# Splitting a weight slab inside the attention on ScalarE and VectorE in quarters, and starting the attention on the other banks

**Profile.** One profiled execution on the slowest core, in us unless ns is written; L12 is line 12 of the kernel. 1 busy time (PEld: TensorE's weight loads), 2 busy tenths in 40 slices (PEclk: granted clock), 3 DMA queues, 4 the chain that ended last, 5 costly groups with the idle time before them and its releaser, 6 DMA issues.

```text
span 1827.4 us, 23614 instructions
## 1 busy us (share of the span) xinstructions
PE 1787.4 (98%) x8864; PEld 1440.4 (79%) x8864; DVE 1207.9 (66%) x1768; ACT 713.5 (39%) x961; POOL 169.9 (9%) x44
## 2 busy tenths in 40 slices
PE   7999999999999999999999999999989999999998
PEld 7895788888887988688888888788656878888886
DVE  5357886886877545867886877863776454455556
ACT  5323442332433513353332332646776442222222
POOL 0000000000000000000000000000120234444442
PEclk9999999999999999999999999999999999999999
DMA  6330334333332242123334333253300212222221
GB/s 265 116 115 24 118 114 142 127 121 138 115 122 97 82 136 94 49 103 138 120 124 146 115 115 138 83 167 120 100 1 2 92 70 93 92 92 95 103 102 69
DMA packets 30992, 194.25 MB, mean 106 GB/s; under 512 B 5456, under 2 KB 5840, under 8 KB 8656
## 3 DMA queue, kind: packets, MB, share of 16 engines
q1 hardware_dynamic: 22752, 156.77, 24.7%
q10 hardware_dynamic: 8176, 36.58, 6.0%
HBM read 187.04 MB, written 2.11 MB: 104 GB/s over the span
## 4 chain that ended last, share of the span: by engine, by line
PE 89%; DVE 5%; issue 3%; ACT 2%; DMA 1%; POOL 0%; DVEq 0%; SPq 0%; ACTq 0%; PEldq 0%
PE ps L482 28%; PE ps L484 27%; PE ps L483 27%; PE ps L628 1%; PE ps L640 1%; DVE pb L2187 1%; PE ps L904 0%; PE ps L555 0%; PE ps L612 0%; PE ps L815 0%; DMA x<-in_xin 0%; DVE k L1806 0%; ACT wh L1061 0%; ACT pb L1469 0%; DMA raw<-in_weights 0%
## 5 line engine op out<-in xcount | busy, mean ns | idle before, releaser
L482 PE MATMUL ps<-xh,wh 128*128 128x512 f32 x1440 | 568.0, 394 | 15.0 <-DVE xl L1653 9.7
L484 PE MATMUL ps<-xh,wl 128*128 128x512 f32 x1440 | 561.3, 390 | 0.0
L483 PE MATMUL ps<-xl,wh 128*128 128x512 f32 x1440 | 561.1, 390 | 0.0
L1061 ACT ACTIVATE wh<-raw 128x2048 fp32r<-128x2048 f32 x144 | 275.4, 1914 | 457.2 <-DMA raw<-in_weights 452.7
L482 PEld LDWEIGHTS ps<-xh,wh 128*128 128x128 f32 x1440 | 270.8, 188 | 75.1 <-issue 17.1
L1700 DVE TENSOR_TENSOR wl<-raw,wh 128x2048 fp32r<-128x2048 f32 x109 | 249.1, 2286 | 112.7 <-ACT wh L1061 112.5
L484 PEld LDWEIGHTS ps<-xh,wl 128*128 128x128 f32 x1440 | 270.7, 188 | 57.0
L483 PEld LDWEIGHTS ps<-xl,wh 128*128 128x128 f32 x1440 | 270.9, 188 | 56.7 <-issue 1.9
L453 POOL TENSOR_TENSOR wl<-raw,wh 128x2048 fp32r<-128x2048 f32 x35 | 161.1, 4605 | 1616.7 <-ACT wh L1061 1616.7
L2262 DVE TENSOR_TENSOR ymix<-ymix,ps 128x512 f32<-128x512 f32 x112 | 74.3, 683 | 149.5 <-PE ps L484 144.8
L482 PE MATMUL ps<-wh,ah 128*128 128x512 f32 x432 | 170.9, 396 | 1.6 <-DVE al L1922 1.0
(11 more groups left out here) (289 smaller groups left out, 2212.7 us busy)
## 6 DMA issues: line engine op xcount, KB each, us to landing
raw<-in_weights SPq DMA_DIRECT2D x144, 1024.0 KB, 4.8
adab<-in_ada ACTq DMA_DIRECT2D x22, 1024.0 KB, 4.8
t<-in_cst ACTq DMA_DIRECT2D x1, 3200.0 KB, 10.3
turned<-q ACTq DMA_DIRECT2D x8, 256.0 KB, 4.1
turned<-k ACTq DMA_DIRECT2D x8, 256.0 KB, 4.2
adab_tail<-in_ada ACTq DMA_DIRECT2D x2, 1024.0 KB, 9.2
out_y<-x SPq DMA_DIRECT2D x8, 256.0 KB, 2.0
raw<-in_weights SPq DMA_DIRECT2D x2, 512.0 KB, 6.8
```

The lines of the kernel that those rows point to most:

```text
L482: pe.matmul(out, w_hi, m_hi, start=start, stop=False)
L483: pe.matmul(out, w_hi, m_lo, start=False, stop=False)
L484: return pe.matmul(out, w_lo, m_hi, start=False, stop=stop)
L1061: act.activation(wh[:, s, :], raw[:, s, :], ACT.Copy).then_inc(hi_made, 1)
```

**Old kernel.**

| | before |
|---|---|
| time, median of 3 | 1834.46 us (1830.84 to 1836.74) |
| profiled execution, its own time | 1829.21 us |
| span of the profiled execution | 1827.4 us |
| mean granted TensorE clock | 0.998 |
| TensorE matmul busy | 1787.4 us (98%) |
| VectorE busy | 1207.9 us (66%) |
| ScalarE busy | 713.5 us (39%) |
| GpSimd busy | 169.9 us (9%) |

**Task.**

```python
def hybrid_mixer(h, w_in, ...):
    z = h @ w_in
    g_rnn, x_rnn, q, k_c, v_c, k_s, v_s, k_w, v_w, gate_logits = jnp.split(z, splits, axis=-1)
    rnn = jax.nn.gelu(g_rnn) * rg_lru(causal_depthwise_conv(x_rnn, conv_w, conv_b), ...)
    att = nsa_attention(q, k_c, v_c, k_s, v_s, k_w, v_w, gate_logits, ...)
    y = jnp.concatenate([rms_norm_2(rnn, norm_rnn_out), rms_norm_2(att, norm_att_out)], axis=-1)
    return y @ w_out

# each branch of nsa_attention, for one query block
s = jnp.einsum('bgrqd,bgkd->bgrqk', qb, keys) - slopes * distance
s = jnp.where(visible, s, NEG)
o = jnp.einsum('bgrqk,bgkd->bgrqd', jax.nn.softmax(s, axis=-1), values)
out = gates[0] * o_c + gates[1] * o_s + gates[2] * o_w
```

**Change tried.**

`PIECED` is slab `WO2 + 2`, cut in 4 pieces of 512 columns. ScalarE makes the high pieces after units 3, 6, 7 and 8, VectorE the low pieces after units 10 to 13. The recurrent output's high parts move to after units 12, 14, 16 and 17, and their low parts go from GpSimd to VectorE, after units 14, 16, 18 and 19. Unit `U` takes the bank pair `(U + 1) % 2` in place of `U % 2`. The copies of `project(8)` are made one half at a time, the first one when the first half of the projection is done; a one-column `Exp` stands between them; unit 0's scores wait for the projection before (`project(7)`) alone. The two staging copies of the next round are made after `v` 4 and `v` 5 in place of both after `v` 4.

```diff
+PIECED = WO2 + 2
+PIECES = 4
+PIECE = SLABW // PIECES
+HIGH_AT = (3, 6, 7, 8)
+LOW_AT = (10, 11, 12, 13)
+RNN_HIGH_AT = (12, 14, 16, 17)
+RNN_LOW_AT = (14, 16, 18, 19)
...
-            for n in range(OWN, OWN + 3):
+            for n in range(OWN, PIECED):
                 low(n, n % RING)
-            for i in range(4):
-                pool.wait_ge(nh4_ready, i + 1)
-                pool.tensor_tensor(xl[:, i, :], gg[:, i, :], xh[:, i, :].bitcast(F32), ALU.subtract).then_inc(rnn_low, 1)
-            low(OWN + 3, (OWN + 3) % RING)
+            low(PIECED + 1, (PIECED + 1) % RING)
...
-            project(8, ms=(0,))
+            project(8, ms=(0,), half=half_done)
...
-                            last = pe.matmul(ps[:, 2 * (U % 2) + g, 0:w], tok, ksw[h, v // 4, 0:w], start=True, stop=True)
+                            last = pe.matmul(ps[:, 2 * ((U + 1) % 2) + g, 0:w], tok, ksw[h, v // 4, 0:w], start=True, stop=True)
...
+            pe.wait_ge(proj2_evac, 6)
+            scores(0)
             pe.wait_ge(proj2_evac, 7)
-            scores(0)
             scores(1)
...
             stage(0)
-            keep_projection(8)
+            act.wait_ge(half_done, LAYERS * W_OUT + 1)
+            keep_projection(8, (0,))
+            act.activation(soft[:, 3, 17:18], eps[:, :], ACT.Exp)
+            keep_projection(8, (1,))
             exps(0)
...
                 keep_turned(U)
-                if U == 3:
-                    after(PROJ[8])
-                if U in (5, 6, 7, 10):
-                    i = (5, 6, 7, 10).index(U)
+                if U in HIGH_AT:
+                    i = HIGH_AT.index(U)
+                    act.wait_ge(raw_loaded[PIECED % RING], PIECED // RING * 16 + 16)
+                    ins = act.activation(wh[:, PIECED % RING, i * PIECE:(i + 1) * PIECE], raw[:, PIECED % RING, i * PIECE:(i + 1) * PIECE],
+                                         ACT.Copy)
+                    if i == PIECES - 1:
+                        ins.then_inc(hi_made, 1)
+                if U in RNN_HIGH_AT:
+                    i = RNN_HIGH_AT.index(U)
                     act.wait_ge(nt4_ready, i + 1)
                     act.activation(xh[:, i, :], gg[:, i, :], ACT.Copy).then_inc(nh4_ready, 1)
-                if v == 4 and r < 3:
-                    stage(r + 1)
+                if v in (4, 5) and r < 3:
+                    stage(r + 1, (v - 4,))
...
                 weigh(U)
+                if U in LOW_AT:
+                    i = LOW_AT.index(U)
+                    dve.wait_ge(hi_made, PIECED + 1)
+                    part = slice(i * PIECE, (i + 1) * PIECE)
+                    ins = dve.tensor_tensor(wl[:, PIECED % RING, part], raw[:, PIECED % RING, part], wh[:, PIECED % RING, part].bitcast(F32),
+                                            ALU.subtract)
+                    if i == PIECES - 1:
+                        ins.then_inc(slab_split, 1)
+                if U in RNN_LOW_AT:
+                    i = RNN_LOW_AT.index(U)
+                    dve.wait_ge(nh4_ready, i + 1)
+                    dve.tensor_tensor(xl[:, i, :], gg[:, i, :], xh[:, i, :].bitcast(F32), ALU.subtract).then_inc(rnn_low, 1)
```

More of the change, by code:

```diff
@@ L489, in split @@
                     return slab_split, n + 1
+                if isinstance(n, int) and n == PIECED:
+                    return slab_split, OWN + 1
                 if isinstance(n, int) and n <= FF0:
-                    return late_split, n + (1 - OWN)
-                return late_split, n - OWN
+                    return late_split, n + (1 - OWN if n < PIECED else -OWN)
+                return late_split, n - (OWN + 1)
             def slab_fm(n, s, b0, fresh=None, half=None, kts=tuple(range(KT)), start=True, stop=True, first=False, free=None, ready=None,
@@ L763, in _, with project @@
             evacs = (None, None, 1, 2, 3, None, None, 4, 5)
-            def project(c, ms=(0, 1)):
+            def project(c, ms=(0, 1), half=None):
                 n = PROJ[c]
@@ L774, in project @@
                 else:
-                    slab_fm(n, n % RING, 2 * (c % 2), fresh=(nl_ready, 4 * KT) if c == 0 else None, ms=ms)
+                    slab_fm(n, n % RING, 2 * (c % 2), fresh=(nl_ready, 4 * KT) if c == 0 else None, ms=ms, half=half)
             def compress(kv, part):
@@ L889, in scores @@
                             w = (i + 1) * P
-                            last = pe.matmul(ps[:, 2 * (U % 2) + g, 0:w], tok, ksw[h, v // 4, 0:w], start=True, stop=True)
+                            last = pe.matmul(ps[:, 2 * ((U + 1) % 2) + g, 0:w], tok, ksw[h, v // 4, 0:w], start=True, stop=True)
                         else:
-                            last = pe.matmul(ps[:, 2 * (U % 2) + g, i * 32:i * 32 + N_CMP], tok, kcT[h, 0:N_CMP], start=True, stop=True)
+                            last = pe.matmul(ps[:, 2 * ((U + 1) % 2) + g, i * 32:i * 32 + N_CMP], tok, kcT[h, 0:N_CMP], start=True, stop=True)
                 last.then_inc(s2_done, 1)
@@ L1016, in _ @@
             up2(0, FF0, FF0 % RING, fresh=(nl_ready, 5 * KT))
-            pe.wait_ge(slab_split, OWN + 1)
+            pe.wait_ge(slab_split, OWN + 2)
             with pe.Fori(0, NG2 // 3 - 1) as it:
@@ L1348, in after, with keep_projection @@
                     high(n + RING, n % RING, (n + RING) // RING)
-            def keep_projection(c):
-                used(PROJ[c])
+            def keep_projection(c, ms=(0, 1)):
+                if ms[-1] == 1:
+                    used(PROJ[c])
                 b0 = 2 * (c % 2)
-                for m in range(2):
+                for m in ms:
                     if c == 0:
@@ L1370, in keep_projection @@
                         last = act.activation(q2[:, 2 * (c - 7) + m, :], bank(b0 + m), ACT.Copy, scale=-HD ** -0.5)
-                if c not in (3, 4):
+                if c not in (3, 4) and ms[-1] == 1:
                     last.then_inc(proj2_evac, 1)
@@ L1454, in _, with stage @@
             over_partitions(g3row, 3)
-            def stage(r):
-                for g in range(2):
+            def stage(r, parts=None):
+                for g in (0, 1) if parts is None else parts:
                     act.activation(tsl[:, r % 2, g, :], alibi, ACT.Copy, scale=slopes[:, r + 4 * g:r + 4 * g + 1]).then_inc(staged2, 1)
@@ L2151, in minima @@
                         dve.memset(soft[:, 3, at:at + 1], 0.0)
-                        dve.tensor_tensor_reduce(out=pb[:, U % 3, g, 0:w], in0=ps[:, 2 * (U % 2) + g, 0:w], in1=tsl[:, r % 2, g, S - w:S],
+                        dve.tensor_tensor_reduce(out=pb[:, U % 3, g, 0:w], in0=ps[:, 2 * ((U + 1) % 2) + g, 0:w], in1=tsl[:, r % 2, g, S - w:S],
                                                  scale=1.0, scalar=3e38, op0=ALU.add, op1=ALU.min,
@@ L2160, in minima @@
                         dve.scalar_tensor_tensor(blocks(U, g), alibi_c[:, :, 0:N_CMP], slopes[:, r + 4 * g:r + 4 * g + 1],
-                                                 ps[:, 2 * (U % 2) + g, 0:P].rearrange("p (i c) -> p i c", c=32)[:, :, 0:N_CMP],
+                                                 ps[:, 2 * ((U + 1) % 2) + g, 0:P].rearrange("p (i c) -> p i c", c=32)[:, :, 0:N_CMP],
                                                  ALU.mult, ALU.add).then_inc(cmp_step, 1)
```

**Estimate beforehand.** The prediction took the attention as bound by the hand-over between TensorE, VectorE and ScalarE, no single engine. Nearly all of 8.9 us back, less 4 us added, nets 5 us; with 1.4 us at the start, about 6.4: 1828.1 us, range 1823 to 1832.5.

**After the run.** The edit hardly moved the run time (-0.37%).

| | before | changed |
|---|---|---|
| time, median of 10 | 1833.33 us (1829.03 to 1836.74) | 1825.45 us (1823.09 to 1828.68) |
| ratio to before, 95% interval | | 0.9963 (0.9952 to 0.9974) |
| profiled execution, its own time | 1829.21 us | 1827.77 us |
| span of the profiled execution | 1827.4 us | 1826.0 us |

The change makes the kernel 0.37% faster (0.26 to 0.48%): 0.0037 x 1833.33 = 6.8 us by the ratio; the two medians are 7.9 us apart. The two profiled executions are only 1.4 us apart, and that needs a word: the ten times of the changed kernel lie in two groups, five from 1823.09 to 1824.07 us and five from 1826.83 to 1828.68 us, and the profile is of the upper group. What sets the groups apart is not settled by what follows.

A forecast was written before the change was run, and what follows sets the result against it.

The forecast's parts named there:

- the start: At the start of the attention: early table load and unit 0's scores straight after the projection bring the first exponential 1.4 us forward.
- the main cause: Nine disturbed attention units: VectorE's scaling pair takes 3.85 us beside GpSimd's subtraction; removing GpSimd returns nearly all of 8.9 us.
- ScalarE's undivided copy: In the disturbed units: the 1.90 us high part delayed the exponentials, so VectorE idled 1.12 us, part of the 8.9 us.
- The added work: In the attention: eight ScalarE copies and eight VectorE subtractions, each estimated 0.6 us; about half counts, 4 us in all.
- The gain passes to the end: Behind the attention: TensorE is busy without a gap, so the whole gain, about 6.4 us, reaches the kernel's end.

**Why the prediction was right in its sum, and wrong at the start.**

Forecast were 1828.1 us and a gain of 6.4 us from a baseline of 1834.46; measured were 1825.45 us and a gain of 6.8 us by the ratio, 7.9 us by the medians. The direction, the size and the main cause hold; one step was wrong and another mis-sized, and the two partly cancelled. That the sum came so near is in part luck.

**The main cause: GpSimd's subtraction no longer holds up VectorE inside the attention.** Before, one VectorE scaling pair took 3.85 us in place of 0.73 while GpSimd's 4.51 us subtraction ran. TensorE idled 3.64 us behind it and then worked at half its clock until about 1337 us:

```profile
1330.70 1.05 PE L904 MATMUL ps<-keep,pb 128*128 128x128 f32 x4 [3.64 <-DVE pb L2187]
```

Without GpSimd the stretch around it fell from 30.93 to 24.55 us. With the new split alone, the start left as it was, the kernel gained 5.4 us (ratio 0.9970). With the low parts given back to GpSimd and the rest of the change kept, the gain shrank to a ratio of 0.9992, an interval that includes no change, and a pair took 3.55 us again. This step of the prediction was right; the runs do not part the long subtraction of the slab from the four short ones of the recurrent output, which moved together. The Trainium skill, "SBUF — State Buffer", section "SBUF: two separate sides", describes a port pair shared by VectorE and GpSimd as an exclusive lock, which GpSimd's instructions contend for with VectorE's in a 2-port mode or with two SBUF inputs: the one that starts first holds it for its whole instruction and the other fully blocks. That the scaling is one of these operations no row shows but the hold itself. On the hold the traces agree: these two pairs ended 0.5 us behind the end of GpSimd's instruction (1330.88 and 1330.40 us in the kernel before, 1347.89 and 1347.41 with the low parts given back).

**ScalarE's undivided copy was a small part.** The prediction named VectorE's wait of 1.12 us behind that 1.90 us copy as a part of the loss. With the copy left whole and only the low parts moved, the wait was still 1.12 us, and the kernel was as fast as the changed one (ratio 0.9962); the stretch took 0.5 us more.

**The added work cost less than forecast.** The step said that about half of the additions on ScalarE and VectorE would show, 4 us. The two stretches took 24.55 + 22.50 us, against 2 x 22.06 us clean: 2.9 us, if GpSimd's part was given back in full. (Sixteen operations of 0.6 us are 9.6 us, and half of that is 4.8; the sum took 4.) The four subtractions of slab pieces and the four of the recurrent output took 0.69 us each, a little over the estimate of 0.6, but most of them stood where VectorE would have waited: in the second of the stretches VectorE is busy 3.9 us more and the round is 0.4 us longer, so its idle time fell from 4.9 to 1.5 us. So the attention gained 5.9 us there, where 5 were forecast.

**The start did not bring 1.4 us.** The step said that loading exp's table ahead, and letting unit 0's scores follow the projection, would bring the first exponential 1.4 us forward. With the new start alone the kernel did not gain (ratio 1.0007, 0.9994 to 1.0020). The step left out two things.

The first is VectorE, which must take unit 0's row minimum ahead of the exponential and has 2.73 us of recurrent work before it. In the kernel before it idled 0.84 us between the two, so no more than that could be won there. With the new start and a slab only 0.81 us late the row minimum followed the recurrent work at once, and the first exponential came 0.7 us earlier, counted from the start of the last projection matmul (2.12 us in place of 2.83); the start as a whole was 0.3 us shorter.

The second is a ScalarE that is late. The step was read from an execution in which ScalarE did not wait for its slab. In the changed kernel's profile it had waited 2.35 us, which also put VectorE's work back: the first exponential came 0.85 us later than before, and the start was 3.9 us longer. The 1.28 us table load then stands between the two query copies, TensorE waits 2.21 us for the second one, and its granted clock falls from 1.00 to 0.5, which is from 2.4 to 1.2 GHz, for some 7 us. With the old start and the same lateness (2.46 us) the first exponential came as late (3.78 us against 3.68), but the gap was 1.23 us, the clock did not fall, and the start was 3.4 us shorter. The Trainium skill, "ScalarE: Activation LUTs", section "What ACT_TABLE_LOAD costs", gives about 1283 ns for a table load; the traces agree with 1.28 us. The load takes this long in either place; the change moved it from behind both query copies to between them.

**The gain passes to the end:** right. From the output projection on, both kernels take 417 us, 417.4 before and 417.5 after.

What stays open: why one slab lands late in some executions (ScalarE's wait for it was 0 to 3.8 us over the seven profiles), and what makes the times of one kernel spread. The late slab under the new start is probably one part of it: in the profiles it cost 3.9 us, and the two groups of the changed kernel lie about as far apart. It is not all: with the old start and the new split three of nine times were above 1827 us too, and the clock fell in other places in some executions. That the new start makes lateness dear is shown by the pair of old and new start, and the traces put it down to the early table load; a kernel without that load alone took 1823.55 us in the median, but that rests on five times, and its profile met a slab only 1.07 us late, so it is not shown that the load alone is to blame.

**What to carry to other kernels.**

When VectorE is in the loop that sets the pace, a long GpSimd instruction beside it can cost more than its work would on VectorE itself: look for a VectorE operation whose duration is several times its usual one and that ends just behind one of GpSimd's. Cut moved work into pieces, and put them where the trace shows the receiving engine waiting. A table load moved ahead is free only if it stays off the path when its engine is late: put it behind the work that others wait for, and check it in more than one execution. Before counting on an earlier start, check what every engine in the loop still has to finish ahead of it.

**What the runs showed of the hardware.**

- GpSimd's subtraction does not hold up every VectorE operation. With the low parts given back to GpSimd, the row minimum, which reads PSUM and SBUF, took its usual 0.55 us in the middle of GpSimd's 4.51 us, while the scaling from SBUF to SBUF behind it waited until that had ended. In the kernel before, a 1.28 us subtraction of GpSimd stretched a scaling pair from 0.87 to 1.83 us.
- TensorE's granted clock fell to 0.5 behind gaps of 2.15, 2.21, 2.88, 3.62 and 3.64 us among the small matmuls of the attention, and stayed at 1.00 across gaps of 1.17 and 1.23 us. The length of one gap does not decide it: at the end of the attention a gap of 1.41 or 1.42 us had full clock behind it in six profiles and half clock until about 1402 us in the seventh. The stretched pair of 1.83 us cost TensorE two gaps of 0.73 us when the new start was put into the kernel before, and the clock fell behind them; behind the same pair in the kernel before it stayed at 1.00.
- The 2.21 us gap in the start of the changed kernel, with the half clock behind it, came to a start 3.9 us longer than before.
